# Reordering work at four stage borders of a two-layer trunk: first FFN, gMLP mixing, attention's last chunk, tail

## What was changed

Seven edits in four places. (1) First FFN: the token sums `s5` and `s1` are made right behind the last split, and the last block's three plain results are taken apart, with `s6` and the weight sums of the first unit between them; the PSUM pairs of the first FFN's units alternate the other way round, and the bank rotation begins three banks on. (2) gMLP: the mixing products of a feature chunk are issued behind the u projections of the next, catching up over chunks 1 to 4. (3) Attention: the last chunk's transposition is issued ahead of output product 5 and not 8, and its copy ahead of addition 4 and not 8. (4) Tail: the last step on the second block's output moves from behind addition (8, 2) to between the split and the reciprocal of the third block.

```diff
@@ -312,7 +312,7 @@
 
     def pairs_of(k):
 
-        return (0, 1, 2, 3) if k % 2 == 0 else (3, 2, 1, 0)
+        return (0, 1, 2, 3) if (k % 2 == 0) != (k < HCH) else (3, 2, 1, 0)
 
     def PP(p):
         return PS[:, 2 * p:2 * p + 2, 0:HW]
@@ -373,7 +373,7 @@
 
     def tensor_program(e):
         w = Waiter(e)
-        turn = list(range(8))
+        turn = [(i + 3) % 8 for i in range(8)]
         freed = [None] * 8
 
         def take(bk, event, by):
@@ -618,7 +618,25 @@
                 if d % 2:
                     mm.also("done", *name)
 
+        def mix(done, upto):
+
+            for n in range(done, upto):
+                fc, b = n // NB, n % NB
+                chs = split_range(b)
+                w.wait_ge(vec, "ln", chs[-1])
+                ev = ("mix", fc, b)
+                out = bank(ev, (vec, *ev))
+                for i2, ch in enumerate(chs):
+                    if ch < 8:
+                        i = e.matmul(out[:, i2 * 128:(i2 + 1) * 128], V[:, fc, ch * 128:(ch + 1) * 128], WsT[:, fc // 2, :],
+                                     start=True, stop=True)
+                    else:
+                        i = e.matmul(out[:, 256:258], V[:, fc, 1024:1152], WsTt[:, fc // 2, :], start=True, stop=True)
+                i.then_inc(mm.sem, mm.up(*ev))
+            return upto
+
         def gmlp(s):
+            mixed = 0
             for q in range(8):
                 name = ("gv", q)
                 W = piece(name, 256)
@@ -651,18 +669,7 @@
                     project(("gu", fc, b), lambda kc: W[:, kc, fc % 2 * 128:fc % 2 * 128 + 128], s.norm, b, (vec, "gu", fc, b))
                 if fc % 2:
                     mm.also("done", *name)
-                for b, (t0, n) in enumerate(BL):
-                    chs = split_range(b)
-                    w.wait_ge(vec, "ln", chs[-1])
-                    ev = ("mix", fc, b)
-                    out = bank(ev, (vec, *ev))
-                    for i2, ch in enumerate(chs):
-                        if ch < 8:
-                            i = e.matmul(out[:, i2 * 128:(i2 + 1) * 128], V[:, fc, ch * 128:(ch + 1) * 128], WsT[:, fc // 2, :],
-                                         start=True, stop=True)
-                        else:
-                            i = e.matmul(out[:, 256:258], V[:, fc, 1024:1152], WsTt[:, fc // 2, :], start=True, stop=True)
-                    i.then_inc(mm.sem, mm.up(*ev))
+                mixed = mix(mixed, [0, 4, 8, 12][fc] if fc < 4 else 3 * fc + 3)
             out_proj(s, V, ("gate", KC - 1))
 
         def xattn(s):
@@ -695,7 +702,7 @@
                 w.wait_ge(vw_in[h], "vw", s.name)
             for n, (d, b) in enumerate(out_order(s)):
                 t0, nb = BL[b]
-                if n == 8:
+                if n == 5:
                     turn_probs(8)
                 w.wait_ge(vec, "turn", s.name, 8 if b == 2 else split_range(b)[-1])
                 ev = ("xa", s.name, 0, d, b)
@@ -1064,6 +1071,8 @@
                 if s.last and d == 1 and b > 0:
                     split(FINAL, [b - 1])
                     recip(FINAL, b - 1)
+                elif s.last and (d, b) == (8, 2):
+                    continue
                 elif s.last and b > 0 and d in (2, 4, 6, 8):
                     final_step(b - 1, d // 2 - 1)
 
@@ -1130,15 +1139,25 @@
                         plain_rest(s, d // 4 - 1, b - 1)
                 add_late()
                 split(0, [b])
+                if b == NB - 1:
+                    token_sum(s, S5, A11, A12, ALU.add, "s5")
+                    token_sum(s, S1, A11, A22, ALU.add, "s1")
                 recip(0, b)
-            token_sum(s, S5, A11, A12, ALU.add, "s5")
-            plain_rest(s, 0, NB - 1)
-            token_sum(s, S1, A11, A22, ALU.add, "s1")
-            plain_rest(s, 1, NB - 1)
+            w.wait_ge(vec, "hid", s.name, s.plain - 1, NB - 2)
+            gate(s, 0, NB - 1)
+            gate(s, 1, NB - 1)
             token_sum(s, S6, A11, A21, ALU.subtract, "s6")
-            plain_rest(s, 2, NB - 1)
             w.wait_ge(mm, "done", "w13", s.name, s.plain - 1)
-            weight_sums(s, s.plain)
+            weight_sum(s, s.plain, "t7")
+            weight_sum(s, s.plain, "t4")
+            hidden(s, 0, NB - 1)
+            w.wait_ge(vec, "hid", s.name, 0, NB - 1)
+            gate(s, 2, NB - 1)
+            hidden(s, 1, NB - 1)
+            weight_sum(s, s.plain, "t1")
+            hidden(s, 2, NB - 1)
+            weight_sum(s, s.plain, "t6")
+            weight_sum(s, s.plain, "t3")
             second_in_place(s)
             w.wait_ge(vec, "hid", s.name, s.plain - 1, NB - 1)
 
@@ -1287,6 +1306,7 @@
             if s.last:
                 add_late()
                 split(FINAL, [NB - 1])
+                final_step(NB - 2, 3)
                 recip(FINAL, NB - 1)
                 for k in range(4):
                     final_step(NB - 1, k)
@@ -1421,7 +1441,7 @@
                 if ch > 0:
                     turned(ch - 1)
             for n, (d, b) in enumerate(out_order(s)):
-                if n == 8:
+                if n == 4:
                     turned(8)
                 into_x(s, 0, d, b, 1.0)
                 add_late()
```

## The program it belongs to

```python
x = x + 0.5 * swiglu(rmsnorm(x, ffn1_norm[i]), ffn1_w13[i], ffn1_w2[i])
h = rmsnorm(x, mix_norm[i])
x = x + (gmlp_mixer(h, ...) if i == 0 else short_conv_mixer(h, ...))
x = x + mem_cross_attn(rmsnorm(x, xattn_norm[i]), rmsnorm(mem, mem_norm[i]), wq, wkv, wo)
x = x + 0.5 * swiglu(rmsnorm(x, ffn2_norm[i]), ffn2_w13[i], ffn2_w2[i])
...
return rmsnorm(x, final_norm)
```

## Baseline

| | |
|---|---|
| time, median of 3 runs (lowest, highest) | 4851.89 us (4849.96, 5008.15) |
| profiled execution | 4870.03 us, span of its slowest core 4868.5 us |
| spans of the 8 cores | 4835.9 to 4868.5 us |
| PE busy (slowest core) | 4742.6 us, 97% |
| DVE, ACT, POOL busy | 2690.7, 1021.2, 1123.0 us |
| granted TensorE clock, die 0 / die 1 | 0.993 / 0.988 of full speed |

### Profiler output for the unedited kernel

How to read it: one execution, slowest core, us unless ns; L and a number is a source line. 1 busy time by engine, 2 the same in 40 slices (tenths; PEclk the granted TensorE clock), 3 DMA queues, 4 the chain that set the end, 5 groups by cost and what they waited for, 6 DMA issues and landing times.

```text
span 4868.5 us, 93447 instructions; the slowest of 8 cores (4835.9 to 4868.5 us)
## 1 busy us (share of the span) xinstructions
PE 4742.6 (97%) x37442; PEld 3633.3 (75%) x37442; DVE 2690.7 (55%) x4270; ACT 1021.2 (21%) x2131; POOL 1123.0 (23%) x1143
## 2 busy tenths in 40 slices
PE   5999999999999999999999999999999999999997
PEld 3787878778665877868787777877666668788785
DVE  6554545561546845727575554547444477467376
ACT  4110101156235100101420110104001351001014
POOL 0322323220000422404142322323000004224040
PEclk7899999999999999999999999999999999999999
DMA  5376867753331444434456676764344224444435
GB/s 131 74 131 109 148 111 135 124 103 64 81 93 27 88 79 86 85 74 88 82 107 112 128 129 115 146 111 84 73 79 105 69 42 83 78 86 88 84 71 115
DMA packets 98889, 465.03 MB, mean 96 GB/s; under 512 B 8992, under 2 KB 27680, under 8 KB 62624
## 3 DMA queue, kind: packets, MB, share of 16 engines
q0 software_dynamic: 69392, 402.71, 46.7%
q1 hardware_dynamic: 29072, 56.34, 3.6%
HBM read 836.53 MB, written 25.18 MB: 177 GB/s over the span
## 4 chain that ended last, share of the span: by engine, by line
PE 92%; DVE 2%; DMA 2%; ACT 2%; issue 1%; SPq 0%; POOL 0%; DVEq 0%; ACTq 0%; POOLq 0%
PE ps L506 42%; PE ps L569 25%; PE ps L406 10%; PE ps L615 5%; PE ps L460 2%; PE ps L687 2%; PE ps L631 2%; PE ps L704 2%; DMA vdr<-pool_sb 1%; PE ps L470 1%; DMA pool_sb<-w 1%; PE ps L475 1%; DVE t_sb L1252 0%; DMA x_sb<-x 0%; SPq L1693 0%
## 5 line engine op out<-in xcount | busy, mean ns | idle before, releaser
L506 PE MATMUL ps<-h_sb,pool_sb 128*128 128x257 bf16 (+1 forms) x10880 | 1273.9, 274 | 13.4 <-DVE pool_sb L1185 6.9
L569 PE MATMUL ps<-pool_sb 128*128 128x384 bf16 (+1 forms) x8448 | 1238.5, 310 | 3.1 <-DMA pool_sb<-w 3.1
L506 PEld LDWEIGHTS ps<-h_sb,pool_sb 128*128 128x128 bf16 x10880 | 1063.1, 98 | 161.4 <-issue 15.5
L569 PEld LDWEIGHTS ps<-pool_sb 128*128 128x128 bf16 x8448 | 826.5, 98 | 412.2 <-issue 4.2
L506 PE MATMUL ps<-pool_sb 128*128 128x257 bf16 x8160 | 962.6, 274 | 2.2 <-DVE t_sb L1252 1.4
L506 PEld LDWEIGHTS ps<-pool_sb 128*128 128x128 bf16 x8160 | 795.1, 98 | 116.5 <-issue 9.7
L1055 DVE SCALAR_TENSOR_TENSOR x_sb<-ps,x_sb 128x384 f32<-128x384 f32 (+1 forms) x768 | 386.1, 512 | 652.8 <-PE ps L569 652.7
L1529 POOL DMA_DIRECT2D pool_sb<-w x304 | 169.6, 559 | 1945.3 <-PE ps L569 931.8
L406 PE MATMUL ps<-h_sb,pool_sb 128*128 128x384 bf16 (+1 forms) x3648 | 550.7, 313 | 43.7 <-DVE h_sb L1124 31.6
L406 PEld LDWEIGHTS ps<-h_sb,pool_sb 128*128 128x128 bf16 x3648 | 356.6, 98 | 228.8 <-issue 52.0
L849 ACT ACTIVATE t_sb<-t_sb 128x514 f32<-128x514 f32 x170 | 107.4, 632 | 1161.7 <-DVE t_sb L1252 1161.7
(11 more groups left out here) (152 smaller groups left out, 3909.9 us busy)
## 6 DMA issues: line engine op xcount, KB each, us to landing
pool_sb<-w POOLq DMA_DIRECT2D x208, 1024.0 KB, 8.6
pool_sb<-w POOLq DMA_DIRECT2D x64, 576.0 KB, 5.6
pool_sb<-wk POOLq DMA_DIRECT2D x16, 1024.0 KB, 10.5
pool_sb<-wqT POOLq DMA_DIRECT2D x16, 1024.0 KB, 10.4
pool_sb<-wv POOLq DMA_DIRECT2D x16, 1024.0 KB, 10.7
pool_sb<-wo POOLq DMA_DIRECT2D x16, 1024.0 KB, 11.2
pool_sb<-conv_cv POOLq DMA_DIRECT2D x16, 1024.0 KB, 13.5
pool_sb<-w POOLq DMA_DIRECT2D x16, 768.0 KB, 7.8
```

The costliest lines, as they stand in the source:

```text
L506: i = e.matmul(PS[:, 2 * p + half, 0:n], lhs[:, kc, :], rhs[:, kc, half * HW:half * HW + n], start=start and kc == 0, stop=stop and kc == ...
L569: i = e.matmul(out[:, :n], W[:, hc, d % 2 * 128:d % 2 * 128 + 128], HID[:, hc, t0:t0 + n], start=hc == 0, stop=hc == size - 1)
```

## A guess before measuring

TensorE was taken to bound the kernel, busy 4742.6 of 4868.5 us. Terms 5 + 4 + 7 + 0.5 = 16.5 us would give 4835.4 from 4851.9; 15 us was taken off: 4837 us, range 4824 to 4850.

## Measured

The kernel needs nearly the same time, 0.44% less.

The changed kernel's runs take 0.9956 of those of the kernel before, 95% interval 0.9941 to 0.9970, about 21 us less; its fastest run is 4828.4 us against 4849.6. The forecast was 4837 us, so the change is a gain of a few tenths of a per cent, as forecast, a little larger than its point.

What follows compares the result with a forecast made beforehand.

Steps and rivals of the forecast that it cites:

- Attention, forecast 7 us: Attention, two layers: issued three products earlier, the last chunk's transposition and copy are done in time, saving 7 of 7.3 us.
- First FFN, forecast 5 us: First FFN, first unit: `s7`, last token sum on VectorE's chain, lets product `p7` start 5 us earlier, not 6.9.
- gMLP, forecast 4 us: gMLP, before the first mixing product: the second chunk's u projections cover the 4.2 us layer norm wait, saving 4 us.
- Tail, forecast 0.5 us: Tail: the moved step lets ScalarE and VectorE catch up; part comes back between split and reciprocal, leaving 0.5 us.
- The way to the other side: gMLP or first FFN's 41 units: repeated bank waits, 0.5 us a unit, cost 20 us: 4856 us, not faster.

## Looking back

### Why the prediction was right, and the terms that were too small

**The main cause.** TensorE bounds the kernel, and the change takes away waits of TensorE at three borders: in the first unit of the first FFN, ahead of gMLP's first mixing product, and at the transposed last chunk of attention in both layers. That is what was forecast, and the stages show it, each as a mean of four cores: they fall by 6.5, 4.6, 5.4 and 5.9 us, together 22.4 us. The spans of these cores fall by 19.9 us, since small differences elsewhere, 2.5 us at the very end above all, go the other way. The forecast added up to 16.5 us and was then put at 15 without a reason; the measured times fell by 21. What it priced too low is attention and the first FFN.

**Attention, forecast 7 us, measured 11.3.** This is the term that was mis-sized most. The forecast took the two waits of 3.6 us at their length. With the attention edit alone each stage fell from 128.0 to 129.2 us to 122.8 us on all eight cores, more than the wait in each layer. The difference is the clock: before, the granted clock over the 5 us behind the wait was 0.66, part of the stretch at 1.2 GHz instead of 2.4, after TensorE had sat idle for 3.6 us. A kernel with a wait of 2.2 us at the same place took 125.2 us where the clock stayed at 1.00 and 126.9 us where it was 0.97 and 0.69 over the next two stretches of 5 us; 5 x 0.34 is the 1.7 us between them. A wait of 1.3 us left the clock at 1.00 on all eight cores and cost 1.5 us. The Trainium skill, on the page TensorE: Matmul & The Clock Gate, under Terms, prices time at a reduced clock at about that time multiplied by one minus the granted share; the 1.7 us agree with that.

**First FFN, forecast 5 us, measured 6.5.** The mechanism held: two token sums go ahead of the last plain results, `t4` comes sooner, and the gain is smaller than the wait for `t4` (8.6 us on the cores compared here; the forecast read 6.9 on core 5, where the granted clock over the stretch was 0.79 and not 0.94), because later products still wait on VectorE. What was mis-sized is how much earlier VectorE's chain reaches `s7` and with it `p7`. The forecast said 5 us; counted from the unit's first product, `s7` started at 18.74 us before (core 0) and at 12.17 after (core 4), 6.6 us earlier, and the unit's last product at 23.0 and 16.6 us. The stretch shrinks by nearly the same, from 91.7 to 85.4 us on these two cores. Where TensorE is held was named in part: its longest wait is now 3.0 us ahead of `p2`, the product before `p7`, for VectorE's difference `v`, which stands behind the token sum `s2` and two weight sums of the next unit. Behind it, `p7` still waits 1.1 us for `s7` on the cores whose clock stays at 1.00. The clock adds little here: with VectorE's new order alone one core at a clock of 1.00 and one at 0.98 both took 84.7 us, since slower products were followed by shorter waits. That kernel took 84.0 to 84.7 us, as little as the whole change (84.7 to 85.4), so the turned PSUM pairs and the shifted rotation are worth nothing that shows.

**gMLP, forecast 4 us, measured 4.6.** The number is near partly by luck, since two errors offset each other. The 4.2 us wait for the layer norm is gone, but a new one of 1.4 us stands behind the first four late mixing products: a u projection waits until VectorE has emptied a bank. The lower clock behind the old wait, which the forecast left out, makes up for it: it was 0.54 over 5 us on core 0, part of that still in the wait, and it is 1.00 throughout the stage now. TensorE's own busy time in the stage fell with it, on core 0 before against core 4 after from 249.6 to 247.0 us. No kernel had the gMLP edit alone, so that the gain is its own is inferred: the stage took 255.2 us in the kernels that had only the attention or only the first FFN's edit of VectorE's order, and 250.5 us on all eight cores of the change without its tail edit. That the turned pairs and the shifted rotation have no part in it is not shown.

**Tail, forecast 0.5 us.** TensorE's last wait fell from 3.35 to 2.72 us and 0.4 us of that came back between statistics and reciprocal, as forecast; against the change without its tail edit the wait fell by 1.0 us, from 3.7, and 0.2 to 0.3 us came back. Whether it reaches the end is not shown: from the last matmul to the end of the span single cores take 17.6 to 21.6 us with the old tail and 20.2 to 21.7 us with the new one. A theory that the moved step holds up the last stores and costs the 2.5 us by which that stretch grew did not hold: with the tail edit undone it was still 20.3 us. Why it was only 18.5 us in the one profile of before stays open.

**The way to the other side did not come.** Lagging mixing products and turned pairs were feared to make TensorE wait for banks again and again; there is one such wait, of 1.4 us. The rest of the first FFN, behind the first unit's stretch, took 856.8 to 861.1 us before and 856.9 to 859.5 us after on the cores compared.

### What to carry to other kernels

In a kernel whose matrix engine is 97% busy, price a single wait in the list of waits at its length plus the work lost at the lower granted clock behind it, and read that loss from windows of a few microseconds around the wait: here 3.6 us of waiting cost 5.2 to 6.4 us where the clock fell. Where the matrix engine waits for another engine again right behind, as in the first unit, leave the clock out: the next wait takes up the difference. Sums that need only early inputs belong ahead of work that stands at the end of a stage on the same engine; then look for the next hold behind, since it bounds the gain. Compare the same stage core by core: here its length is steady to about 1.3 us, while the spans of cores of one run differ by 7 to 10 us.

### What the runs showed of the hardware

Whether TensorE's granted clock falls behind a wait differed between cores of one execution. A wait of 2.2 to 2.3 us in attention was followed by a fall on two cores of eight and by none on six; one of 1.3 us by none on eight. One of 3.6 us at the same place was followed by a fall in all eight cases on cores 0 to 3 of the kernel before, but in the kernel with VectorE's new order alone in six of eight on cores 4 to 7: attention of layer 1 took 126.6 us on two of them, which is 122.8 + 3.6 and next to nothing for the clock, and 128.3 us on the two others. A fall mostly cost 1.7 us; in layer 1 of the kernel before, two cores came to 129.2 us at a clock of 0.97 over the stage, 0.9 us more than the two at 128.3 us and 0.99. So cores of one run differ by steps of that size.
